# GpSimd's scaling behind the softmax, the last late sums inside the second tile's products, and the first gathers dealt anew

### Which function is being tuned?

```python
x = x + g1 * (concatenate([attn, ssm], -1) @ w_out)        # g1, sh2, sc2: from silu(cond) @ w_ada + b_ada
h = modulate(rmsnorm(x, norm2), sh2, sc2)
# expert_choice_ffn(h): 16 experts, capacity 64 latent tokens and 16 context tokens
aff = softmax(h @ w_router)
g, idx = top_k(swapaxes(aff, 1, 2), cap)
xs = h[idx]
y = (silu(xs @ w_gate) * (xs @ w_up)) @ w_down * g
x = x + g2 * zeros.at[idx].add(y)
```

### What does the change do?

GpSimd's `normed` of the tiles 1, 2 and 3 waits, beside what it waited for, for the tile's finished softmax (`s_aff`). The last pair of late sums moves behind the first three products of the second tile, into PSUM bank 4 instead of 5; VectorE adds its row behind `gain(3, 0)` and ScalarE stores it behind `square(3, 0)`. TensorE's wait for that row moves from the first transposed block to the first product of tile 4. For experts 0 and 1 VectorE gathers 16 token columns instead of 24, GpSimd 32 instead of 24.

```diff
-FIRST_BY_SCALAR, FIRST_BY_VECTOR, FIRST_BY_POOL = (range(0, 24), range(72, SLOTS)), (range(24, 48),), (range(48, 64), range(64, 72))
+FIRST_BY_SCALAR, FIRST_BY_VECTOR, FIRST_BY_POOL = (range(0, 24), range(72, SLOTS)), (range(24, 40),), (range(40, 64), range(64, 72))
@@ ScalarE
-            late_pair_out(7)
...
-            def rooted(tt, beside=None):
+            def rooted(tt, beside=None, pair=None):
                 square(3, tt)
+                if pair is not None:
+                    late_pair_out(pair)
                 if beside is not None:
                     evacuated(beside)
...
-            rooted(0)
+            rooted(0, pair=7)
@@ TensorE, turned_block(0)
                     pe.wait_ge(s_router, ROUTER + 2)
-                    pe.wait_ge(s_late_row, LATE_PAIRS)
@@ TensorE
-            last_tile(0, range(12))
-            pe.wait_ge(s_router, ROUTER + 1)
-            late_sums(7, 5)
-            last_tile(0, range(12, 16))
+            last_tile(0, range(16))
             for tt in range(1, 4):
                 for s in range(5):
                     i = 5 * (tt - 1) + s
                     last_tile(tt, range(3 * s, 3 * s + 3))
+                    if i == 0:
+                        pe.wait_ge(s_x1, START + 15)
+                        late_sums(7, 4)
                     turned_block(i)
...
                 last_tile(tt, range(15, 16))
+            pe.wait_ge(s_late_row, LATE_PAIRS)
             last_tile(4, range(0, 3))
@@ VectorE
-            late_row_added(7, 5)
...
             gain(3, 0)
+            late_row_added(7, 4)
             rooted(0)
@@ GpSimd, normed(tt)
                 pool.wait_ge(s_logged, LOGGED + BLOCKS.index((tt, 3)) + 1)
+                if tt in (1, 2, 3):
+                    pool.wait_ge(s_aff, tt + 1)
```

### Where does the old version spend its time?

One profiled execution on the slowest core, in us unless ns is written; L12 is line 12 of the kernel. 1 busy time (PEld: TensorE's weight loads), 2 busy tenths in 40 slices (PEclk: granted clock), 3 DMA queues, 4 the chain that ended last, 5 costly groups with the idle time before them and its releaser, 6 DMA issues.

```text
span 2301.3 us, 59421 instructions
## 1 busy us (share of the span) xinstructions
PE 2162.0 (94%) x25462; PEld 1482.9 (64%) x25462; DVE 853.1 (37%) x2033; ACT 545.4 (24%) x1485; POOL 647.6 (28%) x668
## 2 busy tenths in 40 slices
PE   5999999999999999999998599999999999999998
PEld 3468888777777777544444576666666666666664
DVE  4124442366767767556627211111111111111101
ACT  3001111144555455434426200000000000000000
POOL 0245774255564555357622200000000000000000
PEclk9999999999999999999999899999999999999999
DMA  9932231354454453877621989999999999999996
GB/s 371 385 100 57 58 95 60 86 153 134 138 150 128 136 148 110 310 264 225 211 101 60 359 350 409 412 415 416 413 415 414 415 416 412 404 412 411 406 405 242
DMA packets 184211, 610.11 MB, mean 265 GB/s; under 512 B 16670, under 2 KB 93176, under 8 KB 156172
## 3 DMA queue, kind: packets, MB, share of 16 engines
q1 hardware_dynamic: 151672, 552.52, 62.3%
q10 hardware_dynamic: 30644, 43.31, 6.0%
q0 software_dynamic: 1632, 10.49, 2.3%
HBM read 587.07 MB, written 19.20 MB: 263 GB/s over the span
## 4 chain that ended last, share of the span: by engine, by line
PE 65%; DMA 23%; DVE 4%; issue 2%; ACT 1%; ACTq 1%; POOL 1%; SPq 1%; DVEq 0%; POOLq 0%
PE PS L2017 16%; PE PS L1667 14%; DMA work<-in_w_gate 12%; PE PS L2031 9%; PE PS L1489 8%; DMA work<-in_w_ada 5%; PE PS L1809 3%; DMA mixT_<-in_w_gate 3%; PE PS L1431 3%; PE PS L1366 2%; PE PS L1661 2%; DMA work<-in_w_down 1%; DMA hT_<-in_w_gate 1%; PE PS L1393 1%; POOL work L2831 1%
## 5 line engine op out<-in xcount | busy, mean ns | idle before, releaser
L2017 PEld LDWEIGHTS PS<-hT_,work 128*64 128x64 f32 x11904 | 421.8, 139 | 115.0 <-issue 66.7
L2017 PE MATMUL PS<-hT_,work 128*64 128x80 f32 x11904 | 438.4, 234 | 47.2 <-DMA work<-in_w_gate 20.2
L2831 POOL TENSOR_TENSOR work<-work 128x512 f32<-128x512 f32 x240 | 322.0, 1342 | 281.2 <-ACT work L1126 270.8
L1809 PE MATMUL PS<-work,mixT_ 128*128 128x512 f32 x640 | 287.4, 603 | 0.0
L2907 POOL DMA_INDIRECT out_y<-mixT_,work x15 | 21.5, 1436 | 815.0 <-DVE mixT_ L2707 815.0
L1667 PE MATMUL PS<-hT_,work 128*128 128x320 f32 x768 | 221.4, 435 | 0.0
L1342 ACT ACTIVATE hT_<-PS 128x480 f32<-128x480 f32 x16 | 9.1, 571 | 892.8 <-PE PS L2017 892.8
L1809 PEld LDWEIGHTS PS<-work,mixT_ 128*128 128x128 f32 x640 | 120.6, 193 | 145.3 <-issue 145.3
L1489 PE MATMUL PS<-work,hT_ 128*128 128x256 f32 x960 | 212.8, 380 | 1.2 <-DMA work<-in_w_in 1.2
L1126 ACT ACTIVATE work<-work,cT 128x512 f32<-128x512 f32 x256 | 174.5, 716 | 126.2 <-DMA work<-in_w_ada 61.8
L1489 PEld LDWEIGHTS PS<-work,hT_ 128*128 128x128 f32 x960 | 180.3, 190 | 26.8 <-DMA work<-in_w_in 1.8
(11 more groups left out here) (348 smaller groups left out, 2458.8 us busy)
## 6 DMA issues: line engine op xcount, KB each, us to landing
work<-in_w_gate SPq DMA_DIRECT2D x47, 2048.0 KB, 22.7
work<-in_w_up SPq DMA_DIRECT2D x46, 2048.0 KB, 27.5
work<-in_w_down SPq DMA_DIRECT2D x45, 2048.0 KB, 28.0
work<-in_w_in SPq DMA_DIRECT2D x80, 512.0 KB, 5.2
work<-in_w_ada SPq DMA_DIRECT2D x147, 256.0 KB, 2.8
work<-in_w_ada SPq DMA_DIRECT2D x16, 2048.0 KB, 17.7
work<-in_w_ada ACTq DMA_DIRECT2D x109, 256.0 KB, 3.3
mixT_<-in_w_up SPq DMA_DIRECT2D x10, 2048.0 KB, 25.9
```

Of the source, the lines that this page charges most:

```text
L1809: last = pe.matmul(bank(tt), mix_at(k)[:, tt * P:(tt + 1) * P], w_out_ring[(2 * n + k // 8) % 3][:, k % 8, :], start=(k == 0), stop=(k == ...
L2017: last = pe.matmul(hidden_at(u, f)[64 * h:64 * h + 64, :], w[:, k % 4, f // 2, f % 2, 64 * h:64 * h + 64], xsT[s][:, k, :], start=opens, s ...
L2831: TT_(acc_ctx[p % 3], acc_ctx[p % 3], prod[i % 2], ALU.add).then_inc(s_padd, 1)
```

### How long did it take before?

| what | value |
|---|---|
| runs | 2287.86, 2291.10, 2299.71 us (median 2291.1) |
| profiled execution | span 2301.3 us from its first to its last instruction; its own time is not among the listed ones |
| last latent column block and routing, 1168.2 to 1282.3 us | 114.1 us |
| of that, TensorE busy | 63.8 us of the first 63.8, 26.6 us of the last 50.3 |
| experts, 1282.3 to 2301.3 us | 1019.0 us, TensorE busy 945.7 us, DMA share 0.98 |
| mean granted TensorE clock | 0.96 from 1168.2 to 1232.0, 0.73 from 1232.0 to 1282.3, 0.99 in the experts |

### What happened to the run time?

Faster: a run takes 0.55% less time than it did.

| kernel | runs | median | range | ratio to before, 95% interval |
|---|---|---|---|---|
| before | 4 | 2293.6 us | 2287.9 to 2299.7 | |
| the change | 4 | 2282.5 us | 2280.7 to 2284.0 | 0.9945, 0.9926 to 0.9965 |

The change saves 11 us by the medians and 12.6 us by the ratio (2293.6 x 0.0055), against 13 us forecast. The profiled execution after took 2283.09 us, with a span of 2281.2 us.

The account below looks back on a forecast made before the run. Between third column block and first expert, TensorE bounds until about 1232 us, then the chain through VectorE. Late sums 5 to 6, softmax 5 to 6, gathers 1.5 sum to 12 to 14 us: 2291 - 13 = 2278 us, range 2267 to 2290.

Parts of the forecast that it names:

- The late sums: At the late sums TensorE idles 5.36 us awaiting GpSimd's last addition; seven products fill it, net 5 to 6 us.
- The softmax: VectorE's softmax scaling: with GpSimd held back, 3.6 us return for tile 3, some 2.3 for tile 2; net 5 to 6.
- GpSimd's start: GpSimd's scaling of the tiles, held back for the softmax, starts only about 1 us later, with slack.
- The gathers: Before the first expert, VectorE's gathers end last and TensorE waits; one batch of eight less saves 1.5 us.
- What would be given back: About 1 us of the late sums' gain may be lost where the first evacuation waits for the row's store.
- they still only shifted: The experts should only shift, as the events that release the weight pieces move along.
- The rival, no gain at 2290 us: Experts at DMA share 0.98, or GpSimd's later scaling holding up ScalarE, leave about 2290 us; within 0.5%: chance 0.33.

### Why was the prediction right, and where its terms were not?

The main cause of the measured 12.6 us is that GpSimd's scaling no longer holds VectorE. With GpSimd's wait added alone the kernel took 2288.7 us, by the ratio 7.1 us less than before (0.31%, 0.18 to 0.44). The late sums moved alone gave 2.5 us (0.11%, 0.00 to 0.21), the new deal of the gathers alone 2.1 us by the ratio (0.09%, an interval that includes zero) and 1.7 us by the trace. The three together are 11.7 us.

The forecast total of 13 us was close, but partly by luck, as two errors of its terms cancelled.

**The late sums: forecast 5 to 6 us, measured 2.5.** The step that failed is the one that took TensorE's idle time of 5.36 us before these sums for the price of every execution. It was one execution's. The cause of the gap was read rightly: filling it took the stretch from the router's bias matmul to the first transposed block from 25.59 to 17.62 us, and with the late sums moved this stretch was 17.62 us in the traces with the sums moved alone and with all but GpSimd's wait too. Where they were not moved, two more traces show the gap at 1.35 and 2.33 us, and the stretch at 19.15 and 21.82 us: a price of 1.5 and 4.2 us, not 8.0. Beyond the gap itself the price is the clock: behind 1.35 us the seven products after the sums took 6.28 us, behind 2.33 us 7.97 us, and behind 5.36 us they took 7.84 us and the sums 1.87 instead of 1.00 us. What varies is how the last late rows of `w_ada` land. GpSimd's last addition of them ended 15.79 us after the bias matmul in the trace before, and 10.68 to 14.19 us after it in the seven others. The last wait for these rows ended 10.6 us after the bias matmul in the trace before, and 8.6 to 10.7 us after it in the others; but GpSimd had three additions left behind it in the trace before, and one or two in the others, so that its end came 5.2 us later against 2.1 or 3.5. TensorE is ready 10.43 us after it (15.79 - 5.36), so with the old order these eight executions would have had gaps of 5.4, 3.8, 3.2, 2.3, 1.5, 1.4, 1.3 and 0.3 us, a mean of 2.4. Why the rows land so differently stays open. The hint was there: the profiled span, 2301.3 us, lay above all timed runs, 10 us above the median of the three that were known.

**The softmax: forecast 5 to 6 us, measured 7.1 in the times and 8.7 to 9.3 in the traces.** The mechanism was right. VectorE's operation on 128x16 elements took 3.88 us and ended within 0.1 us of GpSimd's 4.51 us; with the wait it takes 0.23 us. Tile 0 is a control within the changed kernel: without a wait there, the same operation still takes 2.74 us. What was left out of the sum is TensorE's clock. Waits of 2.26 and 3.54 us on TensorE were each followed by a stretch at a granted clock of 0.75 to 0.79. Without GpSimd's wait, these two stretches took 6.75 and 12.70 us, with it 4.98 and 10.31 us at a clock of 1.00. That is 4.2 us, and the waits themselves give 4.7 us (9.99 to 7.57 and 5.59 to 3.31). The prediction counted 5.9 us of waits and nothing of the clock here, though it had thought of the clock for the late sums. Its other small miss is GpSimd's start, forecast about 1 us later: behind each tile's logits it came 2.3, 0.9 and 2.4 us later for the tiles 1, 2 and 3 (from 1.24, 1.11 and 1.00 us to 3.50, 2.01 and 3.43).

The Trainium skill states the hold on its page "SBUF — State Buffer", in the section "SBUF: two separate sides": VectorE and GpSimd share one pair of ports, whoever comes first has it for the whole instruction, and on VectorE's side this concerns operations in a two-port mode or with two inputs in SBUF. For GpSimd's long scaling the traces agree. Held were the softmax's scaling with two inputs in SBUF (3.88 instead of 0.23 us) and, with GpSimd waiting for tile 2's softmax alone, a `tensor_scalar` of 16x64 (4.41 instead of 0.18 us). Not held was the search for the best eight, whose steps took 0.40 to 0.42 us with and without GpSimd. Beside GpSimd's short operations, its modulation in pieces of 128x128 (3.78 us for eight), no hold for a whole instruction is seen: VectorE's `tensor_tensor` of 16x64, with two inputs in SBUF, took 0.24 us in the changed kernel, against 0.21 us alone in the kernel before. Why is open.

The amounts of the tiles are not independent either. With GpSimd waiting for tile 2's softmax alone, TensorE came 4.2 us earlier to tile 3's logits (12.55 instead of 16.74 us behind those of tile 2). But GpSimd's scaling of tile 3, which follows TensorE's work and so came earlier too, then caught VectorE in the middle of its list, and TensorE waited 5.53 instead of 3.54 us: 2.7 us were left of 4.2. With GpSimd waiting for tile 3's softmax alone 6.15 us came back.

**The gathers: forecast 1.5 us, measured 1.7 in the trace.** The step was that one batch of eight less on VectorE brings expert 0 forward by that batch. With the deal changed alone TensorE started expert 0 3.47 instead of 5.16 us behind the transposes of the lists. GpSimd's fourth batch for expert 0 ended in time: after the whole change it started at 1260.73 and took 1.27 us, so it was done at 1262.00, and TensorE started at 1262.51.

**What would be given back: about 1 us at the first evacuation, nothing in the experts.** At the first evacuation (ScalarE's copy of a transposed block out of PSUM) TensorE waited 0.27 us, and the stretch from the first transposed block to the logits of tile 2 grew by 0.47 us (49.68 to 50.15). With the late sums moved alone the stretch up to expert 0 grew by 0.75 us (104.53 to 105.28). The experts took 1019.02 us before and 1018.69 after, and 1015.5 to 1018.8 us in the six other kernels: with a DMA share of 0.98 they still only shifted. That this is because the weight pieces are released by events that moved along was argued from the kernel; no run tested it.

**The rival, no gain at 2290 us, is out.** It said that the experts or ScalarE's modulation would take the gain back. Neither the experts nor ScalarE took anything back. ScalarE's modulation of tile 3 started at 1240.70 us, 2.0 us behind the end of GpSimd's scaling (1238.73), so the later start of GpSimd cost it nothing there. For tile 1 the slack was just used up: GpSimd's scaling ended at 1214.94 us and ScalarE's modulation started at 1214.97, where 2.3 us lay between them before (1221.87 and 1224.14).

### What carries over to other kernels?

Look in a profile for a short VectorE operation that takes many times its length (here 3.88 instead of 0.23 us) and ends together with a long GpSimd operation. Where the long one has slack and the short one hasn't, let GpSimd start behind it, and read from the trace how much of the slack that uses up. A wait on TensorE costs its length and can cost a lower clock behind it, here 4.7 and 4.2 us; price both. And a wait for a DMA at the end of a busy stretch is one draw of a varying quantity: before a single trace's gap becomes a term of a sum, compare the profiled span with the timed runs.

### What did the runs show of the hardware?

- Gaps of TensorE that differ by 1 us differed in what followed them. Behind the gaps of 1.26 us (the whole change) and 1.35 us (GpSimd's wait alone) the granted clock stayed at 1.00. Behind 2.26 and 3.54 us the granted clock of the next stretch was 0.75 to 0.79, and behind 2.33 us, before the late sums, it was 0.78. There the drop didn't show at once: the late sums' first matmul took 0.59 us behind the 2.33 us as behind the 1.35 us, and 1.03 us behind the 5.36 us of the trace before. The Trainium skill's page "TensorE: Matmul & The Clock Gate", in "HAM oscillation — how this bites in real kernels", describes the same pattern, a wait for data and then a slow start. The gap of 2.26 us shows it here for a wait on another engine.
- Beside GpSimd's scaling of 4.5 us the hold lasted to its end for held operations of both sizes: 16x64 elements stood for 4.41 us, 128x16 for 3.88 us.
